# Opening stage of a two-block network kernel: one table row fetched apart, weight tile 0 split ahead of the first slice, squares of the first norm in their own buffer

## The chip, the cores and the metric

The kernel runs on one core of one Trainium2 chip. The metric is the device time of one execution in microseconds (us). Before the change three executions took 2699.15, 2701.94 and 2704.38 us; their median is 2701.94 us. The engines are called by the names of the profile: PE is the matrix engine (TensorE), PEld its weight load, DVE the vector engine, ACT the scalar engine, POOL GpSimd, and SP the engine that only issues DMAs here.

## The reference, cut to what matters

The network has 256 positions of width 2048. It runs two layers of attention and gated feed-forward, a last norm, and then a hybrid layer of convolution and window attention. The change touches only the start of the first layer:

```python
def rmsnorm(x, g):
    xf = x.astype(jnp.float32)
    y = xf * lax.rsqrt(jnp.mean(xf * xf, axis=-1, keepdims=True) + EPS)
    return (y * g.astype(jnp.float32)).astype(x.dtype)

for layer in range(DEPTH):
    h = rmsnorm(x, attn_norm[layer])
    if layer % 2 == 0:
        p = h @ even_w_in[e]
        # split into qa, ka, va, qb, kb, vb; two attentions follow
```

The kernel needs, for it, the input x transposed, the first row of `attn_norm` as one number per partition and tile, the sum of the squares of x over the width, and the first weight tiles of `even_w_in`.

## The kernel before, in words

x is held transposed, as 16 tiles of 128 features by 256 positions. A product in full precision is made of two cheaper ones: every weight tile and every activation is split into a high part (rounded) and a low part (the rest). A weight tile, called a unit here, is 512 wide in rows and 256 in columns (`raw`, 128 partitions by 1024 numbers). Its way is: SP issues its DMA (`load`), ACT rounds it (`hi`), DVE subtracts (`lo`), and PE multiplies 8 pairs of a 512-column and a 256-column matmul with it (a slice; `mul_T`, L223 and L226). There is a ring of four buffers, so unit u+4 is loaded once `lo` of unit u is done, and `hi` of unit u+4 waits until PE's slice with unit u is done. Four units make a group, with one output tile pair in PSUM. Each engine runs its own program in the order written; only semaphores tie them together.

The opening stage goes so. POOL clears `nat` and `acc` and makes the identity. ACT issues seventeen small DMAs of tables (`setup_act`, L489 on); of them five with norm gains go to one part of `rows`, seven with other tables to another, and four with bias tables to `nat` (two of these on one line). SP issues the four quarters of x in turn with units 0 to 3. PE waits for the five gain rows, transposes them (L548), and transposes the first two quarters of x into PSUM (`x_pe`, L540). For each quarter c, ACT and DVE copy half of it each to `x` (L516, L435), ACT writes the four high parts scaled by the gain (`hs_hi`, L569), DVE the four low parts (`hs_lo`, L576), and then unit c is split (`hi` L201 on ACT, `lo` L207 on DVE). The first group's four slices on PE take the quarters one by one; the transposes of quarters 2 and 3 stand behind its first and second slice, and the transposes of the tables (`tables_pe`) behind the third.

After quarter 3, ACT makes eight squares of 128 by 512 (`square`, L563) into one buffer `sq`, and POOL adds each of them to `acc` (L592). Each square waits until POOL has added the one before it. Only then does ACT go on to units 4 to 7, which the second group needs. DVE has in the meantime `lines_dve` (L441 to L466): copies from PSUM, 33 small copies within SBUF (two of them L447 and L448, sixteen L453, fifteen L458) that build a bias line by steps, copies of columns, and two products of one column. It goes on to `lo` of unit 4 after these. When two slices of the second group are done, PE sums `acc` over the partitions (L662, L663), DVE and ACT make the scale of the norm from it, and DVE drains the first group. POOL, behind its adds, writes the bias lines to memory and reads them back as a 1.5 MB tile `biasE` (L415 to L423).

After this the same pattern of groups is looped for the rest of the layer, and PE pauses at the end of each third group, when its result has to be drained (L981) before the next may start.

Of the kernel before, what the change touches and what calls it, by code (L numbers as in the profile page):

```python
# [16 lines left out]
F32, F32R = mybir.dt.float32, mybir.dt.float32r  # L17
ACT, ALU = mybir.ActivationFunctionType, mybir.AluOpType
P = 128
D, S, FF = 2048, 256, 5632  # L20
KT, FT = D // P, FF // P
# [49 lines left out]
def build(nc, a):  # L71
    Seg.units = Seg.groups_seen = Seg.scaled_seen = 0
    off = [(nc.sbuf_base + 31) // 32 * 32]

    def at(name, shape, dt, offset):
        return nc.alloc_sbuf_tensor_at(name, shape, dt, offset=offset)
# [9 lines left out]
    x = sb("x", [P, KT, S])  # L86
    hs = sb("hs", [P, KT, 2, S], F32R)
    hs_at = off[0] - KT * 2 * S * 4
    region = off[0]
    off[0] += FT * 2 * S * 4  # L90
    fs = at("fs", [P, FT, 2, S], F32R, region)
    os_ = at("os", [P, KT, 2, S], F32R, region)
    o1 = region + KT * 2 * S * 4
    biasE = at("biasE", [P, 12, S], F32, o1)
    xnat = at("xnat", [P, 2, D], F32, o1 + 12288)
    biasC = at("biasC", [P, 16, S], F32, o1)
# [26 lines left out]
    ws = [sb(f"ws{r}", [P, UK, 2, UC], F32R) for r in range(RING)]  # L123
    cross = sb("cross", [P, 2, 2, S])
    qst = sb("qst", [P, 2, 2, S])
    rows = at("rows", [P, 2, P], F32, off[0])
    kst = sb("kst", [P, 2, S])
    nat = at("nat", [P, 4, P], F32, off[0])
    vst = sb("vst", [P, 2, S])
# [54 lines left out]
    def sem(name):  # L184
        name = shared(name)[0]
        if name not in sems:
            sems[name] = nc.alloc_semaphore(name)
        return sems[name]
# [8 lines left out]
    def hi(e, u, j):  # L197

        e.wait_ge(s_raw[j % RING], u * 4 + 16 - 4 * (j % RING))
        e.wait_ge(s_mm, u + 1)  # L200
        e.activation(ws[j % RING][:, :, 0, :], raw[:, j % RING], ACT.Copy).then_inc(s_hi, 1)  # L201

    def lo(e, u, j):

        e.wait_ge(s_hi, u + 1)
        w = ws[j % RING]
        e.tensor_tensor(w[:, :, 1, :], raw[:, j % RING], w[:, :, 0, :].bitcast(F32), ALU.subtract).then_inc(s_lo, 1)  # L207
# [119 lines left out]
    def phase(**fns):  # L327
        phases.append(fns)


    def w(e, name, v):

        if not (isinstance(v, int) and v <= 0):
            e.wait_ge(sem(name), v + shared(name)[1])
# [90 lines left out]
    def setup_dve(e):  # L425
        rise(e, "dve")
        e.sem_inc(s_drain, 2)
        e.sem_inc(s_lo, RING)
        e.memset(ones[:], 1.0).then_inc(sem("ones"), 1)
        w(e, "tabT", 1)  # L430
        e.tensor_copy(gains[:].rearrange("p n t -> p (n t)"), PO[:, 0, 0:80]).then_inc(sem("tabD"), 1)
        w(e, "tabD", 1)
        for c in range(4):
            w(e, "xT", c + 1)
            e.tensor_copy(x[:, 4 * c:4 * c + 2, :], stage(2 * c)).then_inc(sem("x0"), 1)  # L435
            w(e, "x0", c + 1)
            for r in (2 * c, 2 * c + 1):
                hs_lo(e, "n0", 0, r, 2 * r)
            lo(e, c, c)

    def lines_dve(e):  # L441

        w(e, "tabT", 3)
        e.tensor_copy(tab, PO[0:20, 1, 384:416]).then_inc(sem("tabD"), 1)
        e.tensor_copy(rel, PO[0:8, 1, 0:257]).then_inc(sem("tabD"), 1)
        w(e, "tabD", 3)
        e.tensor_copy(lineA[:, 0:127], rel[:, 256:257].to_broadcast([8, 127])).then_inc(sem("lines"), 1)  # L447
        e.tensor_copy(lineA[:, 127:LINE], rev(rel, 256, 257)).then_inc(sem("lines"), 1)  # L448

        for b, n0 in enumerate(T5_STARTS):  # L450
            n1 = T5_STARTS[b + 1] if b < 15 else 256
            m0, m1 = 255 - (n1 - 1), 255 - n0 + 1
            e.tensor_copy(lineB[:, m0:m1], tab[:, b:b + 1].to_broadcast([20, m1 - m0])).then_inc(sem("lines"), 1)  # L453
        for b, n0 in enumerate(T5_STARTS):
            n1 = min(T5_STARTS[b + 1] if b < 15 else 129, 129)
            if b == 0:
                continue
            e.tensor_copy(lineB[:, 255 + n0:255 + n1], tab[:, 16 + b:17 + b].to_broadcast([20, n1 - n0])).then_inc(sem("lines"), 1)  # L458

        w(e, "tabT", 2)  # L460
        e.tensor_copy(lamt[:, 0:4], PO[:, 0, 198:202]).then_inc(sem("tabD"), 1)
        e.tensor_copy(gBC, PO[:, 0, 194:198]).then_inc(sem("tabD"), 1)
        e.tensor_copy(columns, PO[:, 0, 128:194]).then_inc(sem("tabD"), 1)
        w(e, "tabD", 6)
        e.tensor_tensor(lamt[:, 8:9], lamt[:, 0:1], lamt[:, 1:2], ALU.mult).then_inc(sem("lam"), 1)
        e.tensor_tensor(lamt[:, 9:10], lamt[:, 2:3], lamt[:, 3:4], ALU.mult).then_inc(sem("lam"), 1)  # L466

# [24 lines left out]
    def setup_act(e):  # L492
        rise(e, "act")
        def table(part, n, at_row, src, name):
            e.dma_start(rows[at_row:at_row + n, part, :], src.rearrange("(t p) -> t p", p=P)).then_inc(sem(name), 16)
        for l in range(2):
            table(0, KT, KT * l, a["attn_norm"][l], "rowsA")
        for l in range(2):
            table(0, KT, 32 + KT * l, a["ffn_norm"][l], "rowsA")
        table(0, KT, 64, a["final_norm"], "rowsA")  # L500
        table(1, 42, 0, a["b_in_2"][0], "rowsB")
        table(1, 8, 42, a["conv_b_2"][0], "rowsB")
        table(1, 8, 50, a["conv_ln_g_2"][0], "rowsB")
        table(1, 8, 58, a["conv_ln_b_2"][0], "rowsB")
        table(1, 2, 66, a["b_subln"][0], "rowsB")
        table(1, 2, 68, a["c_kv_norm"][0], "rowsB")
        e.dma_start(rows[70:74, 1, :], a["b_lambda"][0]).then_inc(sem("rowsB"), 16)
        w(e, "nat", 1)
        for t in (0, 1):
            e.dma_start(nat[:, t, 0:8], a["a_rel_bias"][0, t * P:(t + 1) * P, :]).then_inc(sem("rowsC"), 16)  # L510
        e.dma_start(nat[0:1, 2, 0:8], a["a_rel_bias"][0, 256:257, :]).then_inc(sem("rowsC"), 16)
        e.dma_start(nat[0:32, 3, 0:20], a["t5_table"]).then_inc(sem("rowsC"), 16)
        w(e, "tabD", 1)
        for c in range(4):
            w(e, "xT", c + 1)
            e.activation(x[:, 4 * c + 2:4 * c + 4, :], stage(2 * c + 1), ACT.Copy).then_inc(sem("x0a"), 1)  # L516
            w(e, "x0", c + 1)
            hs_hi(e, "n0", 0, 2 * c, 4 * c)
            w(e, "x0a", c + 1)
            hs_hi(e, "n0", 0, 2 * c + 1, 4 * c + 2)  # L520
            hi(e, c, c)
        for r in range(8):
            square(e, "n0", r, 2 * r)

    def stage(r):

        c = r // 2
        bank = PG[:, 1, r % 2, :] if c % 2 else PS[:, r % 2, :]
        return bank.rearrange("p (t s) -> p t s", t=2)

    def x_pe(e, c):

        w(e, f"xload{c}", 32)
        if c > 1:
            w(e, "x0", c - 1)
            w(e, "x0a", c - 1)
        for r in (2 * c, 2 * c + 1):
            for t in (0, 1):
                for b in (0, 1):
                    ins = e.transpose(stage(r)[:, t, b * P:(b + 1) * P], xnat[:, b, (2 * r + t) * P:(2 * r + t + 1) * P], ident[:])  # L540
        ins.then_inc(sem("xT"), 1)

    def setup_pe(e):
        rise(e, "pe")
        e.sem_inc(s_mm, RING)
        w(e, "id", 2)
        w(e, "rowsA", 80)
        e.transpose(PO[:, 0, 0:80], rows[0:80, 0, :], ident[0:80, 0:80]).then_inc(sem("tabT"), 1)  # L548
        x_pe(e, 0)
        x_pe(e, 1)  # L550

    def tables_pe(e):
        w(e, "rowsB", 112)
        e.transpose(PO[:, 0, 128:202], rows[0:74, 1, :], ident[0:74, 0:74]).then_inc(sem("tabT"), 1)
        w(e, "rowsC", 64)
        for t in range(4):
            ins = e.transpose(PO[:, 1, t * P:(t + 1) * P], nat[:, t, :], ident[:])
        ins.then_inc(sem("tabT"), 1)

    def square(e, p, g, tile):  # L560

        w(e, p + "acc", g + 1)
        e.activation(sq[:], x[:, bass.ds(tile, 2), :], ACT.Square).then_inc(sem(p + "sq"), 1)  # L563
# [274 lines left out]
        e.tensor_tensor(os_[:, bass.ds(tile, 2), 1, :], PO[:, :, 0:S], os_[:, bass.ds(tile, 2), 0, :].bitcast(F32), ALU.subtract).then_inc(sem(p + "os"), 1)  # L838

    phase(sp=setup_sp, pool=setup_pool, dve=setup_dve, act=setup_act, pe=setup_pe)  # L840
    phase(pool=squares_pool("n0", 8, 1, lambda e: None), dve=lines_dve)
    phase(pool=bias_pool)
    n_pe, n_act, n_dve, n_wait = deferred("n0", gA)

# [5 lines left out]
    def even(seg, p, c0, before):  # L850
# [85 lines left out]
        def start_hooks(name, e):  # L936

            return {k: hooked(e, v) for k, v in {
                "pe": {0: {0: lambda e: x_pe(e, 2), 1: lambda e: x_pe(e, 3), 2: tables_pe}, 1: {1: n_pe[1]}, 2: {0: rnT_pe, 1: lam_pe}},
                "act": {0: {("late", 3): n_act[2]}, 2: {1: rnT_act, 2: lam_act}},  # L940
                "dve": {0: {("late", 3): lambda e: (n_dve[1](e), n_dve[2](e))}, 2: {3: lambda e: (lam_dve(e), mask_dve(e))}}}[name].items()}


# [876 lines left out]
```

## Time and profile before

| | |
|---|---|
| Median of three executions | 2701.94 us |
| The profiled execution, whole | 2700.57 us |
| Its span (first to last instruction) | 2698.7 us |
| PE busy | 2562.7 us, 95% of the span |
| DVE busy | 1655.2 us, 61% |
| ACT busy | 1265.2 us, 47% |
| POOL busy | 114.9 us, 4% |
| Granted PE clock, mean | 0.975 of full |

The whole execution is 1.87 us longer than its span. PE is busy in nearly all of the span, so what can be won is where it is not. The chain that ended last is PE in 62% of its length and DVE in 6%. Of the 40 equal slices in which the profile cuts the span (67.5 us each) the first has PE busy to five tenths, the lowest of all; the change lies in that slice.

### The profile page before, as it was taken

Reading aid. Unit: us, or ns where it says so; the run is one execution under the profiler, and the core shown is the slowest. Engines: PE = TensorE matmul, PEld = TensorE weight load, DVE = VectorE, ACT = ScalarE, POOL = GpSimd, SP = SyncE. Lnnn points to the kernel's source line nnn. Section 1 sums busy time; section 2 is a strip of 40 time slices with the busy share of each in tenths; the row PEclk is TensorE's granted clock in tenths of the full one; section 3 lists DMA queues with packets and bytes.
Section 4 is the critical chain, followed back from the end, with each engine's and each line's share of the span. In section 5 each row is a group of like instructions: output and inputs, shape, how many; then the busy total and the mean of one; then the engine's idle time right before and its main releaser. Section 6 shows DMA issues by size and latency. Waiting matters only on the chain.

```text
span 2698.7 us, 41522 instructions
## 1 busy us (share of the span) xinstructions
PE 2562.7 (95%) x14454; PEld 2226.0 (82%) x14454; DVE 1655.2 (61%) x2280; ACT 1265.2 (47%) x1657; POOL 114.9 (4%) x104
## 2 busy tenths in 40 slices
PE   5999989999999999999999999999999997999976
PEld 4888868888888888887887888888888886888865
DVE  5555546666666655556865666666664445899865
ACT  4444545544444444445454544444444444545543
POOL 2000001000000000000120000000000001000010
PEclk8999989999999999999999999999999998999988
DMA  4554436666666666556544666666666654665533
GB/s 157 173 164 153 151 117 187 186 186 185 185 185 186 186 186 189 188 166 187 152 140 150 185 186 186 185 186 186 184 187 189 188 187 139 179 172 149 180 107 112
DMA packets 462141, 461.87 MB, mean 171 GB/s; under 512 B 16639, under 2 KB 459185, under 8 KB 461674
## 3 DMA queue, kind: packets, MB, share of 16 engines
q1 hardware_dynamic: 459904, 453.63, 55.3%
q0 software_dynamic: 1536, 7.06, 0.8%
q8 instruction: 50, 0.82, 0.1%
q14 instruction: 33, 0.27, 0.0%
q10 hardware_dynamic: 618, 0.09, 0.0%
HBM read 458.58 MB, written 2.14 MB: 171 GB/s over the span
## 4 chain that ended last, share of the span: by engine, by line
PE 62%; issue 28%; DVE 6%; ACT 2%; POOL 1%; DMA 0%; ACTq 0%; DVEq 0%; POOLq 0%
PE PG L223 34%; PE PG L226 17%; PE PG L241 4%; PE PG L244 2%; DVE ws L207 2%; DVE cacc L1396 1%; POOL acc L592 1%; PE PS L765 1%; PE PS L808 1%; PE PO L828 1%; ACT ws L201 1%; PE PS L766 0%; PE PO L829 0%; PE PO L1543 0%; PE PG L1182 0%
## 5 line engine op out<-in xcount | busy, mean ns | idle before, releaser
L223 PE MATMUL PG<-hs,ws 128*128 128x512 f32 x4352 | 1542.7, 400 | 44.8 <-DVE ws L207 17.9
L207 DVE TENSOR_TENSOR ws<-raw,ws 128x1024 fp32r<-128x1024 f32 x860 | 1056.9, 1231 | 733.0 <-ACT ws L201 730.9
L201 ACT ACTIVATE ws<-raw 128x1024 fp32r<-128x1024 f32 x860 | 907.7, 1057 | 918.5 <-PE PG L223 840.7
L226 PE MATMUL PG<-hs,ws 128*128 128x256 f32 x4352 | 1214.0, 284 | 2.1 <-DVE ws L207 2.1
L223 PEld LDWEIGHTS PG<-hs,ws 128*128 128x128 f32 x4352 | 817.7, 190 | 232.9 <-issue 37.5
L226 PEld LDWEIGHTS PG<-hs,ws 128*128 128x128 f32 x4352 | 830.2, 191 | 14.9 <-DVE ws L207 2.5
L223 PE MATMUL PG<-fs,ws 128*128 128x512 f32 x1408 | 491.9, 396 | 0.0
L226 PE MATMUL PG<-fs,ws 128*128 128x256 f32 x1408 | 390.2, 279 | 0.0
L223 PEld LDWEIGHTS PG<-fs,ws 128*128 128x128 f32 x1408 | 263.3, 188 | 62.1
L226 PEld LDWEIGHTS PG<-fs,ws 128*128 128x128 f32 x1408 | 265.1, 188 | 1.4
L285 ACT ACTIVATE cross<-PG 128x512 f32<-128x512 f32 x148 | 88.1, 595 | 257.6 <-PE PG L223 257.6
L223 PE MATMUL PG<-os,ws 128*128 128x512 f32 x512 | 181.7, 401 | 0.0
L379 DVE TENSOR_TENSOR cross<-PG,cross 128x512 f32<-128x512 f32 (+1 forms) x116 | 79.9, 689 | 120.6 <-ACT cross L285 120.5
L226 PE MATMUL PG<-os,ws 128*128 128x256 f32 x512 | 142.6, 284 | 8.6 <-DVE os L923 7.1
L592 POOL TENSOR_TENSOR acc<-acc,sq 128x512 f32<-128x512 f32 x40 | 54.1, 1353 | 1658.6 <-ACT sq L563 1658.6
L223 PEld LDWEIGHTS PG<-os,ws 128*128 128x128 f32 x512 | 96.4, 190 | 22.3
L226 PEld LDWEIGHTS PG<-os,ws 128*128 128x128 f32 x512 | 97.8, 191 | 10.9 <-issue 9.5
L1396 DVE SCALAR_TENSOR_TENSOR cacc<-hc,convw,cacc 128x256 f32<-128x256 f32 x232 | 97.2, 479 | 0.0
L241 PE MATMUL PG<-ws,os 128*128 128x512 f32 x256 | 93.1, 408 | 0.0
L241 PE MATMUL PG<-ws,hs 128*128 128x512 f32 x256 | 90.0, 394 | 1.6 <-DVE ws L207 1.6
L244 PE MATMUL PG<-ws,os 128*128 128x256 f32 x256 | 72.4, 288 | 20.1 <-DVE os L1624 11.0
L244 PE MATMUL PG<-ws,hs 128*128 128x256 f32 x256 | 70.8, 282 | 0.0
(271 smaller groups left out, 1424.3 us busy)
## 6 DMA issues: line engine op xcount, KB each, us to landing
raw<-in_w_gate SPq DMA_DIRECT2D x176, 512.0 KB, 4.5
raw<-in_w_up SPq DMA_DIRECT2D x176, 512.0 KB, 4.4
raw<-in_w_down SPq DMA_DIRECT2D x176, 512.0 KB, 4.3
raw<-in_even_w_in SPq DMA_DIRECT2D x96, 512.0 KB, 3.5
raw<-in_w_in SPq DMA_DIRECT2D x84, 512.0 KB, 3.7
raw<-in_odd_w_in SPq DMA_DIRECT2D x44, 512.0 KB, 3.6
raw<-in_even_w_out SPq DMA_DIRECT2D x32, 512.0 KB, 4.2
raw<-in_odd_w_out SPq DMA_DIRECT2D x32, 512.0 KB, 3.6
```

What stands on the lines that cost most here:

```text
L201: e.activation(ws[j % RING][:, :, 0, :], raw[:, j % RING], ACT.Copy).then_inc(s_hi, 1)
L207: e.tensor_tensor(w[:, :, 1, :], raw[:, j % RING], w[:, :, 0, :].bitcast(F32), ALU.subtract).then_inc(s_lo, 1)
L223: return e.matmul(PG[:, buf, c, :], wh, r, start=st, stop=sp)
L226: return e.matmul(PG[:, buf, c, 0:S], wl, rhs[:, k0 + kk, 0, :], start=False, stop=False)
L241: return e.matmul(out(b)[:, 0:2 * n], hh, w[:, kk, :, cols], start=st, stop=sp)
L244: return e.matmul(out(b)[:, 0:n], hl, w[:, kk, 0, cols], start=False, stop=False)
L285: return e.activation(cross[:, b, part, :], PG[:, b, part, S:2 * S], func, scale=scale, bias=bias)
L379: e.tensor_tensor(c, PG[:, b, 0:m, 0:S], c, ALU.add).then_inc(sem("summed"), 1)
L592: e.tensor_tensor(acc[:], acc[:], sq[:], ALU.add).then_inc(sem(p + "acc"), 1)
L765: e.matmul(PS[:, h, 0:S], q(h)[:, P:S], k(h), start=True, stop=True)
L808: ins = e.transpose(PS[:, h, dst:dst + P], ts[:, h, src:src + P], ident[:])
L1396: e.scalar_tensor_tensor(dst, src, wt, dst, ALU.mult, ALU.add).then_inc(sem("cv"), 1)
```

## The change

There are four parts.

1. The first gain row is fetched by itself into part 0 of `rows` with its own semaphore; PE waits for 16 and not 80 counts, and transposes 16 rows. The other four go to a new part 1 with the semaphore of the other tables, and are transposed later in `tables_pe` (one matmul more) and copied at the end of `lines_dve` (one DVE copy more, of 64 columns).
2. ACT, after its first DMA issue, waits for the clear of `nat` and runs an activation on one column. With it the table load of ACT comes there, ahead of the sixteen other issues.
3. Unit 0 is split ahead of the first quarter, by ACT (`hi(e, 0, 0)`) and by DVE (`lo(e, 0, 0)`), and the transposes of quarter 2 stand ahead of PE's first slice.
4. The squares go into a buffer of their own, `sq16`, that holds all 16 tiles. ACT makes four squares of 128 by 1024, one after each `hi` of units 4 to 7. POOL adds them in eight adds of the old size, without a loop, and no square waits for an add.

```diff
+    sq16 = at("sq16", [P, KT, S], F32, region)
-    rows = at("rows", [P, 2, P], F32, off[0])
+    rows = at("rows", [P, 3, P], F32, off[0])
@@ setup_dve
-        e.tensor_copy(gains[:].rearrange("p n t -> p (n t)"), PO[:, 0, 0:80]).then_inc(sem("tabD"), 1)
+        e.tensor_copy(gains[:, 0, :], PO[:, 0, 0:KT]).then_inc(sem("tabD"), 1)
         w(e, "tabD", 1)
+        lo(e, 0, 0)
         for c in range(4):
...
-            lo(e, c, c)
+            if c:
+                lo(e, c, c)
@@ lines_dve
-        w(e, "tabD", 6)
+        e.tensor_copy(gains[:, 1:5, :].rearrange("p n t -> p (n t)"), PO[:, 0, KT:5 * KT]).then_inc(sem("tabD"), 1)
+        w(e, "tabD", 7)
@@ setup_act
+        table(0, KT, 0, a["attn_norm"][0], "rowsA")
+        w(e, "nat", 1)
+        e.activation(small[:, 0:1], nat[:, 3, P - 1:P], ACT.Copy)
+        table(1, KT, 0, a["attn_norm"][1], "rowsB")
         for l in range(2):
-            table(0, KT, KT * l, a["attn_norm"][l], "rowsA")
-        for l in range(2):
-            table(0, KT, 32 + KT * l, a["ffn_norm"][l], "rowsA")
-        table(0, KT, 64, a["final_norm"], "rowsA")
+            table(1, KT, KT + KT * l, a["ffn_norm"][l], "rowsB")
+        table(1, KT, 3 * KT, a["final_norm"], "rowsB")
...
+        hi(e, 0, 0)
         w(e, "tabD", 1)
         for c in range(4):
...
-            hi(e, c, c)
-        for r in range(8):
-            square(e, "n0", r, 2 * r)
+            if c:
+                hi(e, c, c)
@@
+    def squares4(e, c):
+        e.activation(sq16[:, 4 * c:4 * c + 4, :], x[:, 4 * c:4 * c + 4, :], ACT.Square).then_inc(sem("n0sq"), 2)
+    def squares4_pool(e):
+        w(e, "n0acc", 1)
+        for c in range(4):
+            w(e, "n0sq", 2 * c + 2)
+            for half in (0, 1):
+                w(e, "n0acc", 2 * c + half + 1)
+                t = 4 * c + 2 * half
+                e.tensor_tensor(acc[:], acc[:], sq16[:, t:t + 2, :], ALU.add).then_inc(sem("n0acc"), 1)
@@ setup_pe
-        w(e, "rowsA", 80)
-        e.transpose(PO[:, 0, 0:80], rows[0:80, 0, :], ident[0:80, 0:80]).then_inc(sem("tabT"), 1)
-        x_pe(e, 0)
-        x_pe(e, 1)
+        w(e, "rowsA", 16)
+        e.transpose(PO[:, 0, 0:KT], rows[0:KT, 0, :], ident[0:KT, 0:KT]).then_inc(sem("tabT"), 1)
+        for c in range(3):
+            x_pe(e, c)
@@ tables_pe
-        w(e, "rowsB", 112)
-        e.transpose(PO[:, 0, 128:202], rows[0:74, 1, :], ident[0:74, 0:74]).then_inc(sem("tabT"), 1)
+        w(e, "rowsB", 176)
+        e.transpose(PO[:, 0, KT:5 * KT], rows[0:4 * KT, 1, :], ident[0:4 * KT, 0:4 * KT])
+        e.transpose(PO[:, 0, 128:202], rows[0:74, 2, :], ident[0:74, 0:74]).then_inc(sem("tabT"), 1)
@@
-    phase(pool=squares_pool("n0", 8, 1, lambda e: None), dve=lines_dve)
+    phase(pool=squares4_pool, dve=lines_dve)
@@ start_hooks
-                "pe": {0: {0: lambda e: x_pe(e, 2), 1: lambda e: x_pe(e, 3), 2: tables_pe}, 1: {1: n_pe[1]}, 2: {0: rnT_pe, 1: lam_pe}},
-                "act": {0: {("late", 3): n_act[2]}, 2: {1: rnT_act, 2: lam_act}},
+                "pe": {0: {0: lambda e: x_pe(e, 3), 2: tables_pe}, 1: {1: n_pe[1]}, 2: {0: rnT_pe, 1: lam_pe}},
+                "act": {0: {0: lambda e: squares4(e, 0), 1: lambda e: squares4(e, 1), 2: lambda e: squares4(e, 2), ("late", 3): lambda e: (squares4(e, 3), n_act[2](e))}, 2: {1: rnT_act, 2: lam_act}},
```

How the instructions stand on ACT at the start, before. `rows` and `nat` are the tables, `ws` the split weight unit (its buffers are numbered from 80 here), `hs` the split activation:

```order
L512 DMA nat<-in_t_table 32x20
L516 ACT_TABLE_LOAD
L516 ACTIVATE x<-PS 128x512
L569 ACTIVATE hs<-x,gains 128x256 x4
L201 ACTIVATE ws_80<-raw 128x4x256
L516 ACTIVATE x<-PG 128x512
```

And with the change, from ACT's first instruction (the buffers of `ws` are numbered from 81):

```order
L499 DMA rows<-in_attn_norm 16x128
L502 ACT_TABLE_LOAD
L502 ACTIVATE small<-nat 128x1
L499 DMA rows<-in_attn_norm 16x128
...
L518 DMA nat<-in_t_table 32x20
L202 ACTIVATE ws_81<-raw 128x4x256
L523 ACTIVATE x<-PS 128x512
L590 ACTIVATE hs<-x,gains 128x256 x4
L523 ACTIVATE x<-PG 128x512
```

The table load has gone from behind the DMA issues to behind the first of them, and the rounding of unit 0 from behind the first quarter to ahead of it.

On ACT at the end of the opening stage, before, where `raw` is the unit as loaded and `sq` the buffer of one square:

```order
L201 ACTIVATE ws_83<-raw 128x4x256
L563 ACTIVATE sq<-x 128x512 x8
L201 ACTIVATE ws_80<-raw 128x4x256
L201 ACTIVATE ws_81<-raw 128x4x256
L201 ACTIVATE ws_82<-raw 128x4x256
L201 ACTIVATE ws_83<-raw 128x4x256
L603 ACT_TABLE_LOAD
```

And now, with the new buffer shown as `sq_53`:

```order
L202 ACTIVATE ws_84<-raw 128x4x256
L202 ACTIVATE ws_81<-raw 128x4x256
L539 ACTIVATE sq_53<-x 128x1024
L202 ACTIVATE ws_82<-raw 128x4x256
L539 ACTIVATE sq_53<-x 128x1024
L202 ACTIVATE ws_83<-raw 128x4x256
L539 ACTIVATE sq_53<-x 128x1024
L202 ACTIVATE ws_84<-raw 128x4x256
L539 ACTIVATE sq_53<-x 128x1024
L624 ACT_TABLE_LOAD
```

The eight squares that stood ahead of unit 4 have become four, one behind each unit.

On DVE at the start with the change:

```order
L432 COPY gains<-PO 128x16
L208 TENSOR_TENSOR ws_81<-raw,ws_81 128x4x256
L437 COPY x<-PS 128x512
L597 SCALAR_TENSOR_TENSOR hs<-x,gains,hs 128x256 x4
L437 COPY x<-PG 128x512
```

The subtraction for unit 0 (L208) has moved from behind the first four low parts to ahead of the first copy of x.

## Rows read from the trace of the kernel before

**Rows 1.** Waits of PE in the whole span: total, times, longest.

```profile
PE PG L223 <- DVE ws L207: 17.9, 2, 13.8
PE PG L223 <- DVE vst L981: 14.1, 7, 2.2
...
PE PO L548 <- DMA rows<-in_final_norm: 8.8, 1, 8.8
```

**Rows 2.** Timeline of PE: start, length, what, idle time before and its releaser.

```profile
34.09 0.39 PE L223 MATMUL PG<-hs,ws 128*128 128x512 f32 x1
48.26 0.77 PE L223 MATMUL PG<-hs,ws 128*128 128x512 f32 x1 [13.77 <-DVE ws L207]
```

**Rows 3.** Timeline of ACT and of its DMA queue (ACTq).

```profile
0.90 0.87 ACTq L495 DMA_DIRECT2D rows<-in_attn_norm  x2
8.26 0.33 ACTq L512 DMA_DIRECT2D nat<-in_t_table  x1
10.96 1.28 ACT L516 ACT_TABLE_LOAD   x1 [10.96 <-PE PS L540]
12.75 1.69 ACT L569 ACTIVATE hs<-x,gains 128x256 fp32r<-128x256 f32 x4
29.07 1.05 ACT L201 ACTIVATE ws<-raw 128x1024 fp32r<-128x1024 f32 x1
45.53 3.88 ACT L201 ACTIVATE ws<-raw 128x1024 fp32r<-128x1024 f32 x4
```

**Rows 4.** DMA issues between 1.6 and 2.0 us: size, us to landing.

```profile
raw<-in_even_w_in SPq DMA_DIRECT2D x1, 512.0 KB, 6.1
```

**Rows 5.** Timeline of DVE.

```profile
16.56 0.68 DVE L435 COPY x<-PG 128x512 f32<-128x512 f32 x1
22.18 0.69 DVE L435 COPY x<-PS 128x512 f32<-128x512 f32 x1 [0.99 <-PE PS L540]
31.30 0.17 DVE L444 COPY setm<-PO 20x32 f32<-20x32 f32 x1
31.84 0.76 DVE L447 COPY setm<-setm 8x127 f32<-8x127 f32 x1
32.73 2.37 DVE L453 COPY setm<-setm 20x1 f32<-20x1 f32 x16
33.36 1.29 DVE L453 COPY setm<-setm 20x7 f32<-20x7 f32 x1
34.57 0.23 DVE L453 COPY setm<-setm 20x9 f32<-20x9 f32 x2
35.45 1.26 DVE L458 COPY setm<-setm 20x4 f32<-20x4 f32 x1
37.55 1.22 DVE L465 TENSOR_TENSOR setm<-setm 128x1 f32<-128x1 f32 x1
38.70 0.15 DVE L466 TENSOR_TENSOR setm<-setm 128x1 f32<-128x1 f32 x1
46.60 4.92 DVE L207 TENSOR_TENSOR ws<-raw,ws 128x1024 fp32r<-128x1024 f32 x4 [7.76 <-ACT ws L201]
```

**Rows 6.** Timeline of POOL, two square adds and a later stretch.

```profile
33.33 1.29 POOL L592 TENSOR_TENSOR acc<-acc,sq 128x512 f32<-128x512 f32 x1 [0.81 <-ACT sq L563]
45.77 1.26 POOL L592 TENSOR_TENSOR acc<-acc,sq 128x512 f32<-128x512 f32 x1 [0.81 <-ACT sq L563]
...
2268.56 0.31 POOL L1364 MEMSET maskD<- 128x256 f32 x1
2269.02 0.40 POOL L1367 TENSOR_SCALAR_AFFINE_SELECT maskD<-maskD 128x256 f32<-128x256 f32 x1
```

**Rows 7.** PE in three stretches: busy, granted clock, DMA share, GB/s.

```profile
48.20:54.20 6.00, 5.94 (x19) 0.50 0.82 241
76.00:84.00 8.00, 6.02 (x36) 1.00 0.52 171
114.00:124.00 10.00, 8.08 (x38) 0.83 0.48 153
```

More of the change, by code:

```diff
@@ L495, in table @@
             e.dma_start(rows[at_row:at_row + n, part, :], src.rearrange("(t p) -> t p", p=P)).then_inc(sem(name), 16)
+        table(0, KT, 0, a["attn_norm"][0], "rowsA")
+        w(e, "nat", 1)
+        e.activation(small[:, 0:1], nat[:, 3, P - 1:P], ACT.Copy)
+        table(1, KT, 0, a["attn_norm"][1], "rowsB")
         for l in range(2):
-            table(0, KT, KT * l, a["attn_norm"][l], "rowsA")
-        for l in range(2):
-            table(0, KT, 32 + KT * l, a["ffn_norm"][l], "rowsA")
-        table(0, KT, 64, a["final_norm"], "rowsA")
[L501 to L507, printed above, removed]
+            table(1, KT, KT + KT * l, a["ffn_norm"][l], "rowsB")
+        table(1, KT, 3 * KT, a["final_norm"], "rowsB")
+        table(2, 42, 0, a["b_in_2"][0], "rowsB")
+        table(2, 8, 42, a["conv_b_2"][0], "rowsB")
+        table(2, 8, 50, a["conv_ln_g_2"][0], "rowsB")
+        table(2, 8, 58, a["conv_ln_b_2"][0], "rowsB")
+        table(2, 2, 66, a["b_subln"][0], "rowsB")
+        table(2, 2, 68, a["c_kv_norm"][0], "rowsB")
+        e.dma_start(rows[70:74, 2, :], a["b_lambda"][0]).then_inc(sem("rowsB"), 16)
         w(e, "nat", 1)
```

## The prediction

> **What bounds the kernel now.** I read the waits of PE first. In the opening stage two of them are long. PE sits 8.8 us before its first transpose, until the last of five gain rows has landed, and its longest wait of all, 13.8 us, is for the low part of a weight unit (L207) [rows 1]. The timeline of PE places the second: its last matmul of the first group ends at 34.5, and the next starts at 48.26 [rows 2]. So I went to what makes that unit late. DVE starts the subtraction at 46.60, after 7.8 us idle, released by ACT [rows 5]. ACT starts the rounding at 45.53; the unit before was rounded at 29.07 [rows 3]. Between them ACT made only the eight squares. The adds of POOL take 1.26 to 1.29 us, and before each one POOL is idle 0.81 us until ACT has the next square [rows 6]: a pair of engines that wait for each other, 2.07 us a round. DMA does not matter there: unit 4 was asked for at 16.7 us, when unit 0 had been split.
>
> Then I read DVE in the same stretch, since it must be free too. Its table stage runs from 31.30 to 38.85 [rows 5], hidden under the squares. It is slower than its work. One copy of seven elements takes 1.29 us and starts at 33.36, just behind the add of 33.33; its end, 34.65, is that of the add, 34.62 [rows 5, 6]. The sixteen copies of that line take 2.37 us together, so without the 1.16 us in the one they take 0.075 us each. Three more are held in the same way: the copy at 31.84 (0.76 us), the one at 35.45 (1.26) and the product of one column at 37.55 (1.22, where its twin takes 0.15) [rows 5]. The four holds are 0.6 + 1.16 + 1.13 + 1.07 = 4.0 us of the 7.5. The table stage is 3.5 us of own work and 4.0 us behind POOL's adds. This matters for the change, since it packs POOL's adds closer, exactly beside this stage, and makes DVE the engine that is awaited.
>
> **Part 1, 2 and 3: the start.** The single gain row is no longer late, so the 8.8 us of PE [rows 1] become some 5. What is late next? ACT. It issues its seventeen DMAs from 0.90 to 8.59; the first takes half of 0.87 us [rows 3]. The table load of 1.28 us [rows 3] moves behind this first issue, with the activation of one column (I take 0.15 us, as the one-column product of DVE). All sixteen other issues come 1.45 us later and end at 10.05. Only then can ACT round unit 0, which landed at 1.67 + 6.1 = 7.8 [rows 4]: until 11.1. DVE's subtraction stands ahead of its copies of x, so it holds them: 1.23 us (a quarter of 4.92 [rows 5]) to 12.35, then the copy of 0.68 to 13.05. The high parts start at 13.1, against 12.75 before [rows 3], where the table load had been in their way. That is 0.35 us later, and the low parts too, but behind them there is no subtraction of 1.23 us any more: the copy of the second quarter starts at 15.8, against 16.56 [rows 5]. Gain 0.75 us. From there on the chain is copy, high part, low parts, subtraction, quarter by quarter, as before. For the third quarter DVE had to wait 0.99 us more for PE's transposes at 22.18 [rows 5], which stood behind a slice; these now stand ahead of the slices. Gain 1.0 us. In all the opening ends 1.75 us earlier: DVE begins its table stage at 29.55, and ACT rounds unit 3 at 27.3.
>
> The added matmul of 64 columns and the added copy of 64 columns I put at nothing and 0.1 us: PE has its gap there. Were the issues of ACT to end 0.9 us sooner, since three of them overlap SP's, this part would gain 2.65 us; were they to end 1 us later, 0.75.
>
> **Part 4: the squares.** ACT now goes unit 3, unit 4, square, unit 5, square, and so on. Instructions of 128x1024 follow each other at 0.97 us on ACT (3.88 us for four [rows 3]); a square of that size is not in the trace, and I take the same. A bound from below is nothing less than that, from above twice the time of a square of half the size, 1.26; over four of them that is 1.2 us, and ACT is ahead of POOL anyway. The first square is ready at 27.3 + 2.95 = 30.25, and POOL starts at 30.4. Every later pair is ready before POOL wants it (1.94 us a pair against 2.5). Each add waits only for the one before. Dependent POOL instructions leave 0.15 us between them (2268.87 to 2269.02 [rows 6]). Eight adds and seven gaps: 8 x 1.26 + 7 x 0.15 = 11.1 us, to 41.5. The copies of DVE that slip in between push each add by about one copy, 0.07: 42.0.
>
> Rounding of unit 4 is ready at 29.3, so PE's restart is now set by DVE. Its table stage must pass POOL's adds. In a gap, DVE is released some 0.05 us before the add's end (34.57 against 34.62 [rows 5, 6]) and POOL is back 0.15 us after it: room for two or three copies of 0.07. POOL gets in amid a stream of copies (33.33, between copies 0.07 apart). Seven gaps at two to three are 14 to 21 of the 33 copies. If those of one element pass beside an add, as 15 of them are, the rest is through by the seventh gap, but not the column product behind it, which waits for the eighth add. So DVE is free at 42.0 + 0.3 = 42.3, subtracts unit 4 until 43.5, and PE starts at 43.65, against 48.26. **Gain 4.6 us.** The 1.75 us of the start are in this already, and not to be added: they move the first square.
>
> Both ends: if a single copy passed in a gap, and those of one element were held too, 24 would be left at 42.0; with 0.07 each and the rest of the stage DVE would be free at 44.3 and PE at 45.7, a gain of 2.6. If nothing was held, the table stage ends at 33.1 and PE starts at 34.5, a gain of 13.8. I take 4.6, by the rows of the holds, since every one of four chances to be held was one.
>
> The Trainium skill has a rule on it that speaks against this change ("SBUF — State Buffer", section "Who interferes with whom"): DVE and GpSimd share one pair of ports under an exclusive lock, held for a whole instruction by whichever came first; copies within SBUF that run in a two-port mode, and products of two SBUF inputs, fall under it. The trace agrees, with the 1.29 us copy and the 1.22 us product. The page "VectorE: DVE Perf Modes", section "What auto-detection actually checks", asks for a dimension that isn't one; by it copies of one element stay free of the lock, and the lower end above would be a gain of 3.6 and not 2.6. No row here shows a one-element copy beside an add.
>
> **Behind it.** Two slices after the restart PE needs the sum of the squares. POOL is done at 42.0, before PE has done even one, so no new wait. The four subtractions, the scale, and `biasE` (asked for some 3 us behind POOL's last add, as before) keep their distance from PE's restart within 1 us. PE is without work for 11 us, as against 13.8, so its clock falls as before; it came back to full 6 us after the restart (granted clock 0.50 from 48.2 to 54.2 [rows 7]), and I leave this as it is. Everything later runs the same instructions and is PE's; the gain stays.
>
> Sum: 2700.57 - 4.6 = 2696.0 for an execution like the profiled one. The median of the runs is 1.4 us above the profiled one, so 2701.94 - 4.6 = 2697.3.
>
> **Rivals.**
>
> DVE gets through early. POOL is kept waiting by a stream of copies, or more than three pass in a gap, so that the column product is done before the last add or the adds come behind. For: an add is pushed by whatever DVE has begun. Against: POOL got in at 33.33 at once. Free before the eighth add: PE at 42.1, gain 6.1. Not held at all: 13.8. Time 2688.1 to 2695.8. Chance 0.25.
>
> The table stage comes out later still, with one copy a gap: gain 2.6, 2699.3. It is also what is left if ACT's issues end late. Chance 0.11.
>
> Slower: the clock. A pause of PE of about 2 us at the end of a third group comes seven times, 14.1 us in all [rows 1]. After that of 78 us the clock stayed at full, after that of 117 us it was 0.83 over 10 us, so 1.7 us were lost at half rate (1.2 in place of 2.4 GHz) [rows 7]. Nothing in PE's work tells these two apart, so a start moved by 4.6 us can turn one into the other, either way. From the third more fall on the gain is gone; with five it is 2701.94 - 4.6 + 8.5 = 2705.8. Chance 0.05.
>
> The change doesn't do what it says: the squares wait all the same, for units 5 to 7. These are asked for when the unit before in their buffer is split, some 4 to 13 us ahead of their rounding; the first unit took 6.1 us to land with all of x in flight [rows 4], so the last of them may be late by 2 us, which POOL does not see. It goes with the second rival.
>
> **How the numbers follow.** The forecast has 0.59, with its own range of 2695.8 to 2699 by one fall of the clock more or less. What counts as no change is 0.2%, 5.4 us: 2696.5 to 2707.3. The gain of 4.6 lies just inside. Faster by more takes the first rival (0.25) and somewhat under half of the forecast (0.23): 0.48. Slower by more needs at least six falls, or a mishap not seen: 0.04. The rest, 0.48, is within. Range: 2690.0, which cuts off the last part of the first rival (0.07), to 2700.8, which holds the second and leaves out the third (0.07 with scatter).
>
> **What would show it.** In the changed profile: ACT's last DMA issue ends near 10; the copy of the second quarter starts at 15.8; POOL's adds run from 30.4 to 42 at 1.4 us each; DVE has several copies of 1.3 us between; the subtraction of unit 4 starts near 42.3 and PE restarts at 43.6. If instead POOL's adds last longer than 1.3 us each, and DVE's copies do not, the first rival holds. If PE restarts near 43.6 and the time is not lower, the granted clock of later stretches must be lower than before, and I am wrong on that.

## The result and the profile after

The changed kernel takes 2689.36 us in the median of five executions (2685.72 to 2692.42). The kernel before, now in five executions, takes 2701.73 (2699.15 to 2704.38). The ratio is 0.9955, with a 95% interval of 0.9941 to 0.9970: 12.4 us faster. I had forecast 2697.3 within 2690.0 to 2700.8. The direction was right, the gain was 2.7 times the one named (12.4 against 4.6), and the time lies 0.6 us below the range. One of the sixteen executions of the kernel before that ran beside the first four experiments took 5321.1 us; it is left out of every median and ratio.

The waits of PE of the changed kernel, 0 to 110 us, in the columns of [rows 1]:

```profile
PE PG L224 <- DVE ws L208: 6.0, 1, 6.0
PE PO L568 <- DMA rows<-in_attn_norm: 4.6, 1, 4.6
```

The wait of 13.8 us for the low part of unit 4 [rows 1] is 6.0 us now, and the 8.8 us at the start are 4.6. The timeline of PE places the first of them, then PE's sum of the squares and the first matmul of the third group:

```profile
36.79 0.77 PE L224 MATMUL PG<-hs,ws 128*128 128x512 f32 x1 [5.96 <-DVE ws L208]
44.95 0.59 PE L683 MATMUL PO<-acc,ones 128*128 128x256 f32 x2
53.13 0.47 PE L242 MATMUL PG<-ws,hs 128*128 128x512 f32 x1 [1.60 <-DVE ws L208]
```

And the first matmul of the third group in the kernel before:

```profile
64.83 0.47 PE L241 MATMUL PG<-ws,hs 128*128 128x512 f32 x1 [1.60 <-DVE ws L207]
```

PE restarts at 36.79 and not at 48.26 [rows 2], 11.5 us earlier, where the prediction had 43.65. Its third group starts at 53.13; before, it was 64.83. From here on the two kernels run the same instructions. So this one number, the start of the third group, says how much a version of the opening has won, 11.7 us here. I use it below beside the times, since the rest of the span has a scatter of its own.

Now ACT at the start, for the step on the DMA issues [rows 3]:

```profile
0.90 0.40 ACTq L499 DMA_DIRECT2D rows<-in_attn_norm  x1
1.33 1.28 ACT L502 ACT_TABLE_LOAD   x1 [1.33 <-PEq L1832]
1.46 0.32 ACTq L499 DMA_DIRECT2D rows<-in_attn_norm  x1
1.81 0.91 ACTq L499 DMA_DIRECT2D rows<-in_ffn_norm  x2
2.62 0.20 ACT L502 ACTIVATE small<-nat 128x1 f32<-128x1 f32 x1
7.92 0.33 ACTq L518 DMA_DIRECT2D nat<-in_t_table  x1
8.36 1.06 ACT L202 ACTIVATE ws<-raw 128x1024 fp32r<-128x1024 f32 x1 [5.54 <-DMA raw<-in_even_w_in]
```

The table load runs from 1.33 to 2.61, and in that time the queue of ACT (ACTq) issues the next DMAs, at 1.46 and 1.81. The issues did not wait for it; the last one ends at 8.25, not at 10.05. Rounding of unit 0 starts at 8.36.

And DVE and POOL in the table stage, where the prediction counted the copies in a gap:

```profile
27.65 0.17 DVE L447 COPY setm<-PO 20x32 f32<-20x32 f32 x1
28.53 0.56 DVE L456 COPY setm<-setm 20x1 f32<-20x1 f32 x8
29.02 0.80 DVE L456 COPY setm<-setm 20x4 f32<-20x4 f32 x1
29.96 1.26 DVE L456 COPY setm<-setm 20x14 f32<-20x14 f32 x1
31.88 0.80 DVE L461 COPY setm<-setm 20x4 f32<-20x4 f32 x1
32.81 1.24 DVE L461 COPY setm<-setm 20x14 f32<-20x14 f32 x1
34.73 0.71 DVE L469 TENSOR_TENSOR setm<-setm 128x1 f32<-128x1 f32 x1
35.43 1.21 DVE L208 TENSOR_TENSOR ws<-raw,ws 128x1024 fp32r<-128x1024 f32 x1
36.57 2.28 DVE L208 TENSOR_TENSOR ws<-raw,ws 128x1024 fp32r<-128x1024 f32 x1
...
28.51 1.29 POOL L549 TENSOR_TENSOR acc<-acc,sq 128x512 f32<-128x512 f32 x1 [26.30 <-issue]
29.88 1.31 POOL L549 TENSOR_TENSOR acc<-acc,sq 128x512 f32<-128x512 f32 x1
31.33 1.32 POOL L549 TENSOR_TENSOR acc<-acc,sq 128x512 f32<-128x512 f32 x1
32.73 1.29 POOL L549 TENSOR_TENSOR acc<-acc,sq 128x512 f32<-128x512 f32 x1
34.16 1.26 POOL L549 TENSOR_TENSOR acc<-acc,sq 128x512 f32<-128x512 f32 x1
35.50 2.27 POOL L549 TENSOR_TENSOR acc<-acc,sq 128x512 f32<-128x512 f32 x1
```

Read the ends of DVE's long instructions against those of POOL. The copy of 29.02 ends at 29.82, the first add at 29.80. The copy of 29.96 ends at 31.22, the second add at 31.19. It goes on so: each of the first five adds holds one instruction of DVE. But between two adds pass the held one and three more (of 4, 4, 7 and 9 elements, then of 14, 18, 27 and 165), and the eight copies of one element run at full pace from 28.53 to 29.09 (0.07 us each), beside the add that starts at 28.51. The table stage is through after five adds. Then the subtraction of unit 4 gets in at 35.43, between the fifth add and the sixth, and the sixth is the one that is held (2.27 us and not 1.26). From there product and add take turns, 2.2 us from one product to the next.

### The profile page after: what moved, and what is told of

It is laid out like the page before. It is cut to its first block, busy times and chain, and to the rows that moved or that the text cites. A ratio compares the mean times of both kernels' runs of the same rounds, so it can differ in the third digit from the quotient of the medians.

```text
span 2690.3 us, 41477 instructions
## 1 busy us (share of the span) xinstructions
PE 2567.4 (95%) x14455; PEld 2229.9 (83%) x14455; DVE 1657.8 (62%) x2281; ACT 1263.9 (47%) x1654; POOL 116.7 (4%) x104
## 3 DMA queue, kind: packets, MB, share of 16 engines
HBM read 458.58 MB, written 2.14 MB: 171 GB/s over the span
## 4 chain that ended last, share of the span: by engine, by line
PE 62%; issue 28%; DVE 6%; ACT 2%; POOL 0%; ACTq 0%; DVEq 0%; POOLq 0%
PE PG L224 34%; PE PG L227 17%; PE PG L242 4%; PE PG L245 2%; DVE ws L208 2%; DVE cacc L1417 1%; PE PS L786 1%; PE PS L829 1%; PE PO L849 1%; ACT ws L202 1%; POOL acc L613 0%; PE PS L787 0%; PE PO L850 0%; PE PO L1564 0%; DVE hs L597 0%
## 5 line engine op out<-in xcount | busy, mean ns | idle before, releaser
L208 DVE TENSOR_TENSOR ws<-raw,ws 128x1024 fp32r<-128x1024 f32 x860 | 1059.9, 1234 | 729.6 <-ACT ws L202 727.6
L613 POOL TENSOR_TENSOR acc<-acc,sq 128x512 f32<-128x512 f32 x32 | 43.3, 1354 | 1626.7 <-ACT sq L584 1626.7
L363 DVE TENSOR_TENSOR cross<-PG,cross 128x512 f32<-128x512 f32 x48 | 33.2, 691 | 62.9 <-ACT cross L286 48.2
```

The lines of the kernel that those rows point to most:

```text
L363: return e.tensor_tensor(dst, PG[:, b, :, 0:S], cross[:, b], ALU.add)
L613: e.tensor_tensor(acc[:], acc[:], sq[:], ALU.add).then_inc(sem(p + "acc"), 1)
```

## The experiments

Eight kernels ran. The median of the kernel before on the same chip was 2701.8 us for the first four and 2704.8 us for the other four. Three of the eight ran once only; two executions of the same kernel can differ by 7 us (2698.2 to 2705.5 for the kernel before, beside the first four), so these three are read by their traces and not by their times.

**The squares alone.** The kernel before with part 4 of the change:

```diff
-        for r in range(8):
-            square(e, "n0", r, 2 * r)
-    phase(pool=squares_pool("n0", 8, 1, lambda e: None), dve=lines_dve)
+    phase(pool=squares4_pool, dve=lines_dve)
+                "act": {0: {0: lambda e: squares4(e, 0), 1: lambda e: squares4(e, 1), 2: lambda e: squares4(e, 2), ...
```

> Of the change only the squares part: own buffer, one square of 128x1024 behind each unit, eight adds without waits for them. Everything ahead of it as before, so DVE should begin its table stage near 31.3 us. Theory A (read from the trace of the changed kernel: four of the copies longer than one element pass between two adds of POOL, those of one element run beside an add, and the subtraction of unit 4 gets in ahead of the sixth add): the table stage lasts 7.8 us, PE restarts near 40.4, 7.8 us ahead of the kernel before, 2693.9. Theory B (my prediction's: two or three copies a gap, the column product waits for the eighth add): PE restarts near 45.4, gain 2.9, 2698.8.

Measured: 2693.74 us, ratio 0.9973 (0.9961 to 0.9985). That is theory A in the time (2693.9), in part by luck. In the trace the table stage began 1.3 us later than in the kernel before, at 32.58, as DVE waited 2.08 us for the transposes of quarter 2, and from there it lasted 7.8 us as expected; PE restarted at 41.73, 1.3 us later than theory A had it. The pattern is the same:

```profile
33.95 0.82 DVE L454 COPY setm<-setm 20x4 f32<-20x4 f32 x1
34.91 1.25 DVE L454 COPY setm<-setm 20x14 f32<-20x14 f32 x1
39.54 0.84 DVE L466 TENSOR_TENSOR setm<-setm 128x1 f32<-128x1 f32 x1
40.38 1.21 DVE L208 TENSOR_TENSOR ws<-raw,ws 128x1024 fp32r<-128x1024 f32 x1
```

The same copies are held, and unit 4 is subtracted behind the fifth add again. Theory B falls, and with it my count of two to three copies a gap.

**The start alone.** The changed kernel with the eight squares and POOL's loop as before:

```diff
+        for r in range(8):
+            square(e, "n0", r, 2 * r)
-    phase(pool=squares4_pool, dve=lines_dve)
+    phase(pool=squares_pool("n0", 8, 1, lambda e: None), dve=lines_dve)
...
```

> Of the change everything but the squares part: the gain row alone, the table load behind the first DMA issue, unit 0 split first, the transposes of quarter 2 ahead. Squares as before, eight through one buffer. Theory A (DMA issues of ACT go on beside its table load; the start wins 3.65 us and the rest is a fixed chain behind it): the first square at 26.4, PE restarts near 44.6 against 48.26, 2698.1. Theory B (my prediction's: the issues wait for the table load, the start wins 1.75): restart near 46.5, 2700.0.

Measured: 2698.28 us, ratio 0.9987 (0.9978 to 0.9997), PE restart at 44.29, third group at 60.56. Theory A (44.6, 2698.1). Against 2701.8 the two halves win 8.1 and 3.5 us by their medians, 11.6 together, where the whole change won 12.4; by the start of the third group they win 7.1 and 4.3, of 11.7.

**Quarter 2 back behind the first slice.**

```diff
-        for c in range(3):
-            x_pe(e, c)
+        x_pe(e, 0)
+        x_pe(e, 1)
-                "pe": {0: {0: lambda e: x_pe(e, 3), 2: tables_pe}, ...
+                "pe": {0: {0: lambda e: x_pe(e, 2), 1: lambda e: x_pe(e, 3), 2: tables_pe}, ...
```

> The changed kernel with the transposes of quarter 2 put back behind PE's first slice. Theory A: the first slice starts at once when its low parts are there, near 14.1, runs at half clock for about 4 us, and DVE's copy of quarter 3 comes at 19.2 instead of 18.54, so everything from there on, PE's restart with it, is 0.7 us later (37.5). Theory B (prediction: this part alone wins 1.0 us): 37.8. If another wait covers it, the restart stays at 36.8.

Measured: 2690.53 us in its one execution; restart at 38.76, 2.0 us later than in the changed kernel. Both theories were short (37.5 and 37.8). DVE's copy of the third quarter shows it:

```profile
20.48 0.69 DVE L437 COPY x<-PS 128x512 f32<-128x512 f32 x1 [2.25 <-PE PS L560]
```

It waits 2.25 us, for transposes that stand behind a slice of eight 512-column matmuls. The wait was 0.99 in the profiled execution of the kernel before [rows 5] and 2.08 in the kernel with the squares alone, so it is not a fixed price. It goes with the pace of that slice: in the kernel before, its first five matmuls took 0.57 to 0.77 us each and the last three 0.39 to 0.40; in the other two kernels all eight took 0.63 us or more. With the squares alone the granted clock was 0.50 until 22 us, and in the kernel before 0.99 from 20 us on. In the present run the record of the granted clock reads 1.00 from 16 to 20 us, so why its slice was slow stays open.

**The table load behind the issues.**

```diff
-        w(e, "nat", 1)
-        e.activation(small[:, 0:1], nat[:, 3, P - 1:P], ACT.Copy)
```

> The changed kernel without the one-column activation, so that ACT's table load stands behind all its DMA issues, ahead of the rounding of unit 0. Theory A (the issues go through a queue of their own and do not wait for ACT's work, but ACT's work waits for the issues ahead of it): last issue ends at 8.2 as in the changed kernel, the rounding of unit 0 starts at 9.6 instead of 8.36, and the restart of PE is 1.3 us later, 38.1. Theory B (the load delays the issues): without it they end 1.3 to 1.45 us earlier, near 6.9, the load comes then and the rounding starts at 8.3, restart unchanged at 36.8.

Measured: 2690.60 us in its one execution; last issue until 8.27, rounding of unit 0 at 9.66, restart at 38.10. Theory A to a tenth.

```profile
7.94 0.33 ACTq L516 DMA_DIRECT2D nat<-in_t_table  x1
8.37 1.28 ACT L202 ACT_TABLE_LOAD   x1 [8.37 <-issue]
9.66 1.06 ACT L202 ACTIVATE ws<-raw 128x1024 fp32r<-128x1024 f32 x1
```

With the load taken out from among the issues they end where they ended, at 8.3. To meet to a tenth is luck, as their end varies: it lies between 8.12 and 8.59 in the three profiles with no load among the issues, and between 7.81 and 8.85 in the seven with one. But theory B's 6.9 lies outside of both. So the issues do not wait for ACT's work. ACT's work waits for the issues ahead of it: in all seven profiles with the early load the rounding of unit 0 starts 0.10 to 0.11 us behind the last issue's end, wherever that lies. The row of the changed kernel names the landing of unit 0 as its releaser, but unit 0 had landed near 7.8 (1.67 + 6.1) there, and between 6.6 and 7.8 in the seven. The early activation is worth the 1.3 us of the load.

**No adds.** The eight adds replaced by writes of one column; the sum of squares is left out.

```diff
-                e.tensor_tensor(acc[:], acc[:], sq16[:, t:t + 2, :], ALU.add).then_inc(sem("n0acc"), 1)
+                e.memset(acc[:, 0, 0:1], 0.0).then_inc(sem("n0acc"), 1)
```

> The changed kernel with POOL's eight adds of squares left out (eight writes of one column in their place, so the sum of squares is not computed); all else stands. Theory A (an add of POOL holds DVE's next copy or product until it ends): DVE's table stage from 27.65 on takes 4.1 us instead of 7.8, no copy longer than 0.4 us, the four subtractions behind it 4.9 instead of 7.9, PE restarts near 33.1 instead of 36.8. Theory B (DVE's long copies have another cause, such as ACT or PE working beside it): table stage and restart unchanged.

Measured: 2690.39 us in its one execution. The stage starts at 28.25 here and the first subtraction at 31.99, 3.7 us later, where it was 7.8; the four subtractions take 4.62 us and not 7.86; restart at 33.35.

```profile
29.14 1.24 DVE L456 COPY setm<-setm 20x1 f32<-20x1 f32 x16
30.30 1.11 DVE L461 COPY setm<-setm 20x1 f32<-20x1 f32 x15
31.84 0.16 DVE L469 TENSOR_TENSOR setm<-setm 128x1 f32<-128x1 f32 x1
31.99 4.62 DVE L208 TENSOR_TENSOR ws<-raw,ws 128x1024 fp32r<-128x1024 f32 x4
```

The sixteen copies take 1.24 us as against 2.99 in the changed kernel. Only the adds were taken out, and the holds went with them: theory B falls.

**The adds behind the table stage.**

```diff
         w(e, "n0acc", 1)
+        w(e, "lam", 2)
```

> The changed kernel with POOL's first add waiting until DVE's table stage is done (its last column product). Theory A (what binds behind the restart is the sum of squares, and moving adds only moves the holds): PE restarts near 33.2, 3.6 us ahead of the changed kernel, but the adds run from 31.7 beside four subtractions, 4 x 2.3 + 4 x 1.4 = 14.8 us, to 46.5, against 42.2; PE's sum comes some 1.3 us later than in the changed kernel and so does its third group (54.4 against 53.13): 2690.5, no faster than the changed one. Theory B (the restart decides): third group near 49.5, 2685.8.

Measured: 2691.79 us (0.9958, 0.9942 to 0.9975). PE restarts at 32.31, but two slices later it now waits for the sum:

```profile
32.31 0.47 PE L224 MATMUL PG<-hs,ws 128*128 128x512 f32 x1 [1.88 <-DVE ws L208]
45.52 1.22 PE L684 MATMUL PO<-acc,ones 128*128 128x256 f32 x2 [5.86 <-POOL acc L550]
54.75 0.47 PE L242 MATMUL PG<-ws,hs 128*128 128x512 f32 x1 [0.40 <-DVE ws L208]
```

The restart is won by 4.5 us, and the third group still starts 1.6 us later than in the changed kernel. Theory A; the restart of PE alone is not the measure. Behind it stands a second chain, POOL's adds to PE's sum to the scale. In the changed kernel it was hidden: the last add ended at 42.21 and the sum began at 44.95. What holds for all versions is the distance from the start of this sum to the third group. It is 8.2 us in seven of the ten profiles (56.65 to 64.83 before, 44.95 to 53.13 with the change), 8.3 and 8.5 in the next two kernels, and 9.2 here. So a version wins what it brings the sum forward, and the sum needs both PE's two slices and POOL's last add.

**Units 4 to 6 first, table stage behind.**

```diff
-    phase(pool=squares4_pool, dve=lines_dve)
+    phase(pool=squares4_pool)
-                "dve": {0: {("late", 3): ...
+                "dve": {0: {2: lines_dve, ("late", 3): ...
-                ... 2: tables_pe}, 1: {1: n_pe[1]}, ...
+                ... 2: tables_pe}, 1: {2: n_pe[1]}, ...
```

> The changed kernel with DVE's table stage moved behind the subtraction of unit 6, and PE's sum of squares one slice later. Theory A: PE goes from its first group into the second with no pause over 1 us (second group from 30.8); the adds end near 42, since the port is shared by the same work, so the sum comes near 42 to 43 and PE's third group starts near 50.7 instead of 53.13; 2687.0. Theory B (the wait for the low part of unit 4 was worth all its 6 us): third group near 47.2, 2683.4.

Measured: 2688.56 us, ratio 0.9950 (0.9933 to 0.9968). The wait of 6 us is gone; in its place are two, of 2.5 us for POOL's sum and 4.0 us for the third group:

```profile
41.26 0.70 PE L683 MATMUL PO<-acc,ones 128*128 128x256 f32 x2 [2.50 <-POOL acc L549]
49.55 0.77 PE L242 MATMUL PG<-ws,hs 128*128 128x512 f32 x1 [4.02 <-DVE ws L208]
```

The third group starts at 49.55, 3.6 us earlier than in the changed kernel and 1.1 us earlier than I expected. Of the two theories A was nearer (50.7, where B had 47.2), and its sum at 42 to 43 came at 41.26. The interval of the time overlaps that of the changed kernel (0.9941 to 0.9970), so only the trace parts them.

**Three adds earlier.** The same, with the squares of quarters 0 to 2 in ACT's waits, and three adds let off where DVE copies from PSUM and waits (the squares of quarter 3 stay behind unit 4):

```diff
+            if c:
+                squares4(e, c - 1)
...
+                if c == half == 0:
+                    w(e, "n0lo", 4)
+                elif 2 * c + half < 4:
+                    e.wait_ge(s_lo, RING + 2 * c + half + 1)
```

> The kernel of the run before, and in addition the squares of quarters 0 to 2 made by ACT while it waits for DVE's copy of the next quarter, and POOL's first three adds let off when the low parts of quarter 0, and the subtractions of units 1 and 2, are done, that is into the 1.7 us in which DVE copies from PSUM and waits for ACT. Theory A: three adds cost the chain of quarters 0 to 0.5 us in all, the last add ends near 38.5, PE's sum is made behind its second slice of the group without a wait (39.2), and the third group starts near 47.8; 2684.1. Theory B (each early add delays DVE's chain by its 1.3 us): everything 3 to 4 us later, near 51.5, no better than the run before.

Measured: 2686.27 us in six executions (2680.84 to 2692.28), ratio 0.9939 (0.9923 to 0.9955). The third group starts at 47.71, as theory A had it:

```profile
14.84 1.28 POOL L555 TENSOR_TENSOR acc<-acc,sq 128x512 f32<-128x512 f32 x1 [12.63 <-ACT sq L541]
18.95 1.28 POOL L555 TENSOR_TENSOR acc<-acc,sq 128x512 f32<-128x512 f32 x1 [2.83 <-DVE ws L208]
23.52 1.30 POOL L555 TENSOR_TENSOR acc<-acc,sq 128x512 f32<-128x512 f32 x1 [3.30 <-ACT sq L541]
47.71 0.47 PE L242 MATMUL PG<-ws,hs 128*128 128x512 f32 x1 [3.88 <-DVE ws L208]
```

The three adds cost DVE's chain next to nothing: its low parts of quarter 1 take 1.69 us and not 1.67. By the third group this version is 5.4 us ahead of the changed kernel. By the ratios, both against the kernel before, it is 0.9939 against 0.9955; the two intervals overlap, so the times alone do not part them. It is the best kernel of the study by its ratio, and by the trace. Theory A's other signs held too: the last add ended at 37.51 (38.5 forecast) and PE's sum began at 39.19 (39.2).

## Why the prediction was wrong, by its own steps

**What bounds.** Right. The pair of ACT and POOL made the 13.8 us; with it gone, DVE behind its table stage is what PE waits for; and POOL's adds are what makes the table stage long. The kernel without adds shows it.

**Parts 1 to 3, the start: mis-sized.** I had 1.75 us; by the trace of the changed kernel it is 31.30 - 27.65 = 3.65. The step that failed is "All sixteen other issues come 1.45 us later and end at 10.05". They ended at 8.25. (The trace has sixteen issues in all and so fifteen others; seventeen and sixteen are miscounts, the ends are as read.) I had the other case in the text, "Were the issues of ACT to end 0.9 us sooner", but at half of what happened, 1.8 us, and left it out of the sum. The rows of the kernel before could not tell it: there the load stood behind all issues. The miss stands already at DVE's copy of the second quarter, which I had at 15.8:

```profile
13.99 0.68 DVE L437 COPY x<-PG 128x512 f32<-128x512 f32 x1
```

That is 2.57 us ahead of 16.56 [rows 5], where I had 0.75. From there to the table stage the change wins 1.1 us more (13.66 us against 14.74), close to the 1.0 that I had for the transposes. In the experiment they were worth 2.0 us, but there the wait came back longer than it had been before. In short: 1.7 of the 1.9 us missing here (rounding of unit 0 at 8.36 and not at 10.05) are one wrong assumption, that ACT's queue waits for ACT's work as the work waits for the queue.

**Part 4, the squares: the mechanism right, a count wrong.** The prediction had DVE free at 42.3; it was at 35.43. Of the 6.9 us the start makes 1.9. The other 5.0 are the step "room for two or three copies". Four passed, so that sixteen long copies needed four gaps and not six or seven, and the product behind them waited for the fifth add and not for the eighth. The copies of one element passed beside an add, as assumed. The gap was no longer than I had it: POOL comes back after 0.08 us (29.80 to 29.88) or 0.14 (31.19 to 31.33), and I had 0.15. Three copies start in it, at 29.74, 29.81 and 29.88 in the first, which is still within my count. What the count left out is the held copy, which is done too when the add ends, and makes four. Three adds fewer, at 1.4 us each, are 4.2 of the 5.0 us. The rest are two small terms: I had 0.5 us for copies that push an add, but five adds with their four gaps took 6.91 us (28.51 to 35.42), the sum without a push; and I had 0.3 us from the last add to a free DVE, where it was 0.01.

The rule of the Trainium skill ("SBUF — State Buffer", section "Who interferes with whom") says who holds whom, and the traces agree in every one of the held rows above. What the prediction drew from the Trainium skill's page "VectorE: DVE Perf Modes", section "What auto-detection actually checks", that copies of one element stay free of the lock, is now borne out as well: eight of them took 0.56 us together beside an add. What I made of the two, a number of copies per gap, came from rows too far away.

**Behind it.** Right that no new wait came: the last add ended at 42.21, ahead of PE's sum at 44.95. That this meets my 42.0 is luck. The adds began 1.9 us earlier than forecast, and the last three took 2.27, 2.08 and 2.14 us and not 1.26, as DVE's subtractions held them; I had no term for adds beside subtractions. The four subtractions took 7.86 us for the same reason, and not 4.92 [rows 5]. Right too that the clock would fall in the pause and come back: it was at 0.52 of full from 36.80 to 42.50 and at 1.00 after.

```profile
36.80:42.50 5.70, 5.70 (x18) 4.89 (x19) 5.70 (x3) 0.00 (x0) 5.48 (x4) 0.52 0.65 196
42.50:48.00 5.50, 5.50 (x32) 4.84 (x31) 1.22 (x2) 1.51 (x2) 1.93 (x3) 1.00 0.67 212
```

(Columns: stretch and length, busy time of PE, PEld, DVE, ACT and POOL, granted clock, DMA share, GB/s.)

**The rivals.** The first one was the nearest in its sign and its range of times (2688.1 to 2695.8): DVE got through before the last add, and three adds came behind the table stage. It named two reasons. "More than three pass in a gap" is what happened. That POOL is kept waiting by a stream of copies is not: adds one to five took 1.26 to 1.32 us. Its first price was short even so: it freed DVE one add early (6.1 us), and the trace freed it three adds early. The rival of the clock did not decide, but it is real. The profiled execution of the changed kernel won 11.7 us until the third group and only 8.4 in the whole span (2698.7 against 2690.3). PE had the half clock for a stretch of 13.7 us around 1421 us:

```profile
1414.70:1428.40 13.70, 9.88 (x32) 0.51 0.17 52
```

(Columns: stretch and length, PE busy, granted clock, DMA share, GB/s.) At the same place of the program, 11.7 us later, the kernel before had 0.88 over 13.7 us. There the lead was lost: matched by ACT's instructions, the changed kernel is 12.2 us ahead at 1399 us of the kernel before and 9.4 us at 1466. Over all ten profiles the part of the span behind the start of the third group lies between 2633.2 and 2639.5 us, though all run the same instructions there. The highest is of the kernel without adds, which runs on other numbers; without it the highest is 2637.2, a scatter of 4 us. With one profile of each kernel I take it for chance and not for a property of a version, as the executions of the kernel before alone differ by 7 us.

**The numbers.** My range ended at 2690.0 on purpose, leaving out the last part of the first rival. What should have been in it is that two errors of the same sign, the start and the count, can add up: 0.9 us more at the start and a DVE that is free before the eighth add were each in the text, but never together.

## What to carry to other kernels

Where two engines hand a buffer to and fro, a buffer of its own frees both, but count next what each will then run beside: here 4 of the 7.8 us of DVE's table stage are holds by POOL, and PE waits behind them. Put an engine's long reads where its partner works from PSUM or waits; three adds moved there cost DVE's chain next to nothing here. And measure a change of an opening stage at the first point where the chains join again, not at the first wait that gets shorter: in one of these kernels the restart came 4.5 us earlier and the third group 1.6 us later.

## What the runs showed of the hardware that I had not expected

- DMA issues of ACT go on while ACT loads a table: issues at 1.46 and 1.81 inside a load from 1.33 to 2.61. Work written behind the issues does wait for them (first rounding at 8.36, last issue until 8.25).
- Between two adds of POOL, which leave 0.08 or 0.14 us between them, four copies of DVE of more than one element get done: the held one and three more. The next one is held. So it was in the changed kernel; with units 4 to 6 first, a gap of 0.15 us (35.54 to 35.69) let four more pass and not three.
- A large product of DVE (1.23 us) and an add of POOL (1.26 us) take strict turns, 2.2 us a pair, with neither served twice, in the changed kernel and in four of the others (the squares alone, quarter 2 behind, the late table load, the adds behind the table stage).
